# Hybrid GLA and Fourier layer on one core: order of the opening, and the end of the feed-forward half by half

## The diff under test

Four parts. (1) The order of loads: x one tile ahead, the low-rank and q weights before the last four pieces of the modulation weights, k's weights right behind; the row part of the positions is loaded as 2 x 4,096 values and spread over the partitions by a matmul with a 0/1 matrix, where it was loaded with each row repeated over 64 partitions. (2) Maximum, scale and split of the low-rank and q weights run between the pieces of the modulation; the scratch of x's squares moves to another buffer for that. (3) The low-rank product is put on four strips of 32 output rows, the partial sums being added by the decay product, whose weights are stored four times; low-rank and q are taken token block by token block, q's two column tiles from the two rings. (4) At the end squares are summed per half; the gate is multiplied in per half (`gate_y`), and `finish` is one pass that scales and adds to x.

```diff
-    for what in "x0 a0 x1 a1 x2 x3 a2 x4 a3 x5 x6 a4 x7 x8 a5 a6 a7".split():
+    for what in "x0 x1 a0 x2 a1 x3 x4 a2 x5 x6 a3 x7 x8 w0 w1 a4 a5 a6 a7".split():
         n = int(what[1])
-        start.append(("x" if what[0] == "x" else "rows", n))
+        start.append(({"x": "x", "a": "rows", "w": "chunk"}[what[0]], n))
         if what[0] == "a" and n >= 1:
             start.append(("out", n - 1))
...
         if what == "x":
+            if n + 2 < NT:
+                a_keys.append(("pos", n + 2))
             b_keys += [("xT", n, h) for h in range(2)]
         elif what == "rows":
             a_keys.append(ada1[n])
-        else:
+        elif what == "out":
             b_keys.append(("mod", ada1[n]))
-            if n == 5:
-                b_keys.append(("sum", 0))
+            if n == 3:
+                b_keys += [("sum", 0), ("sum", 1)]
...
-    for i in range(G_A):
-        a_keys += z_uses(i)
-        if i == LR:
-            b_keys.append(("sum", 1))
+    for t in range(TB):
+        a_keys += [("z", LR, 0, t), ("z", Q, 0, t)]
+        b_keys += ([("sum", 2)] if t == 1 else []) + [("z", Q, 1, t)]
+    for i in range(Q, G_A):
+        if i > Q:
+            a_keys += z_uses(i)
...
+        row_of = gex[0:2, 0, 0:P]
...
                 if what == "x":
-                    if n % 2 == 1:
-                        load_pos(n)
                     load_x(n)
+                    if n == 0:
+                        sp.dma_start(row_of, a["k_row_of"]).then_inc(s_pos[0], 16)
+                        sp.dma_start(posr, a["k_pos_row"].rearrange("(j r) n -> r j n", r=2)).then_inc(s_pos[0], 16)
+                        sp.dma_start(posc, a["k_pos_col"]).then_inc(s_pos[1], 16)
                 elif what == "rows":
                     load_ada(n)
-                if (what, n) == ("x", NT - 1):
-                    load_chunk(sp, 0)
-            load_chunk(sp, 1)
-            sp.dma_start(ghb[:], a["g_head"][0].rearrange("h v -> (h v)").partition_broadcast(P)).then_inc(s_misc, 16)
+                elif what == "chunk":
+                    load_chunk(sp, n)
+            load_chunk(sp, 2)
             sp.wait_ge(s_wa2, 1)
-            for d in range(2):
-                sp.dma_start(wa2[RANK * d:RANK * d + RANK, 256 * d:256 * d + 256], a["w_a2"][0, d]).then_inc(s_misc, 16)
+            for part_ in range(4):
+                for d in range(2):
+                    r = 2 * RANK * part_ + RANK * d
+                    sp.dma_start(wa2[r:r + RANK, 256 * d:256 * d + 256], a["w_a2"][0, d]).then_inc(s_a2, 16)
             for j in range(NT):
                 x_ready(sp, j)
                 sp.dma_start(xkeep[P * j:P * j + P, :], x1[:, j, :]).then_inc(s_xst, 16)
-            for c in range(2, len(zin)):
+            sp.wait_ge(s_ssq, 2 * NT)
+            sp.dma_start(ghb[:], a["g_head"][0].rearrange("h v -> (h v)").partition_broadcast(P)).then_inc(s_misc, 16)
+            for c in range(3, len(zin)):
...
+            def f_half_mean(j):
+                pool.wait_ge(s_fss, j + 1)
+                step(nc.gpsimd.tensor_scalar(fsm[:, j:j + 1], fss[:, j:j + 1], 1.0 / D, EPS, ALU.mult, ALU.add))
+            def f_rstd(j):
+                pool.wait_ge(s_fss, NT + j + 1)
+                c, late = slice(j, j + 1), slice(NT + j, NT + j + 1)
+                step(nc.gpsimd.tensor_scalar(fss[:, late], fss[:, late], 1.0 / D, fsm[:, c], ALU.mult, ALU.add))
+                power(frs[:, c], fss[:, late], neg[:, 0:1], s_frs)
             for j in range(NT):
-                pool.wait_ge(s_fss, 2 * (j + 1))
-                rstd(frs[:, j:j + 1], fsm[:, j:j + 1], fss[:, 2 * j:2 * j + 2], D, s_frs)
+                f_half_mean(j)
+            for j in range(NT):
+                f_rstd(j)
...
+                    if n == 4:
+                        chunk_high(act, 0)
+                        chunk_high(act, 1)
...
+            def evac_first(t):
+                key = ("z", LR, 0, t)
+                bank = A.take(act, key)
+                nc.scalar.activation(lrS[:, TBW * t:TBW * t + TBW], bank[:, 0:TBW], ACT.Copy,
+                                     scale=wcof[:, LR:LR + 1]).then_inc(A.read(key), 1)
+                for m, ring in enumerate((A, B)):
+                    key = ("z", Q, m, t)
+                    bank = ring.take(act, key)
+                    nc.scalar.activation(qT[:, m, TBW * t:TBW * t + TBW], bank[:, 0:TBW], ACT.Copy,
+                                         scale=wcof[:, Q:Q + 1]).then_inc(ring.read(key), 1)
...
+            for t in range(TB):
+                evac_first(t)
...
-            for j in range(NT):
-                B.wait_read(act, B0 + UB * (NG - 1) + NT + j)
-                squares(acc[j], fss[:, 2 * j:2 * j + 2], s_fss)
+            for n in range(2):
+                for j in range(NT):
+                    B.wait_read(act, B0 + UB * (NG - 1) + NT * n + j)
+                    squares(acc[j][:, 512 * n:512 * n + 512], fss[:, NT * n + j:NT * n + j + 1], s_fss)
...
+            def spread_pos(j):
+                key = ("pos", j)
+                pe.wait_ge(s_pos[0], 32)
+                bank = A.open(pe, key)
+                mm(bank[:], row_of, posr[:, j - 1, :], True, True).then_inc(A.filled(key), 1)
+            spread_pos(1)
             for what, n in start:
                 if what == "x":
+                    if n + 2 < NT:
+                        spread_pos(n + 2)
                     for h in range(2):
                         turn(("xT", n, h), xh[n % 2][:, 512 * h:512 * h + 512], lambda: pe.wait_ge(s_xh, n + 1))
                 elif what == "rows":
                     mod_rows(ada1[n])
-                else:
+                elif what == "out":
                     mod_out(n, ada1[n])
-                    if n == 5:
+                    if n == 3:
                         chunk_total(0)
+                        chunk_total(1)
...
+            def rank_tile(t):
+                key = ("z", LR, 0, t)
+                wh, wl = pair(LR)
+                Hh, Hl = z_block(t)
+                pe.wait_ge(s_tl, 2 * t + 1)
+                bank = A.open(pe, key)
+                terms = [(k, x) for k in range(KT) for x in ((wh, Hh), (wh, Hl), (wl, Hh))]
+                for n, (k, (w, h)) in enumerate(terms):
+                    if n == len(terms) // 2:
+                        pe.wait_ge(s_tl, 2 * t + 2)
+                    r = 2 * RANK * (n % 4)
+                    out = bank[r:r + 2 * RANK, 0:TBW].rearrange("p (j t) -> p j t", j=TB)
+                    ins = nc.tensor.matmul(out, w[:, k, :], h(k), start=n < 4, stop=n >= len(terms) - 4,
+                                           tile_position=(0, r), skip_group_check=True)
+                ins.then_inc(A.filled(key), 1)
+            pe.wait_ge(s_wlo, 1)
+            for t in range(TB):
+                rank_tile(t)
+                if t == 0:
+                    pe.wait_ge(s_wlo, 2)
+                if t == 1:
+                    chunk_total(2)
+                for m, ring in enumerate((A, B)):
+                    key = ("z", Q, m, t)
+                    up_tile(key, 0, Q, m, *z_block(t), ring=ring).then_inc(ring.filled(key), 1)
+            for i in range(Q, G_A):
                 pe.wait_ge(s_wlo, i + 1)
-                for n, key in enumerate(z_uses(i)):
+                for key in z_uses(i) if i > Q else []:
                     if i in TFORM:
                         _, _, m, t = key
-                        if i == LR:
-                            pe.wait_ge(s_tl, 2 * t + 1)
-                            ins = up_tile(key, 0, i, m, *z_block(t), 2 * RANK, lambda: pe.wait_ge(s_tl, 2 * t + 2))
-                        else:
-                            ins = up_tile(key, 0, i, m, *z_block(t))
+                        ins = up_tile(key, 0, i, m, *z_block(t))
                     else:
                         ins = row_tile(A, key, 0, i, range(KT), *z_rows(key[3]), CW)
                     ins.then_inc(A.filled(key), 1)
...
-                dve.wait_ge(s_pos[(j - 1) // 2], 48 if j <= 2 else 32)
-                own.did(V.tensor_tensor(x1[:, j, 0:512], x1[:, j, 0:512], posr[:, j - 1, :], ALU.add))
+                if j == 1:
+                    dve.wait_ge(s_pos[1], 16)
+                bank = A.take(dve, key)
+                V.tensor_tensor(x1[:, j, 0:512], x1[:, j, 0:512], bank[:], ALU.add).then_inc(A.read(key), 1)
...
+                    if n == 3:
+                        for c in range(2):
+                            totals(("sum", c), 1)
+                            chunk_scale(c)
                     if n == 4:
-                        chunk_max(dve, 0)
-                    if n == 6:
-                        totals(("sum", 0), 1)
-                        chunk_scale(0)
+                        for c in range(2):
+                            chunk_low(dve, c)
+                elif what == "chunk":
+                    chunk_max(dve, n)
             finish_gains(0, R_GPM)
-            chunk_low(dve, 0)
```

(96 more changed lines are left out.)

## What the kernel has to compute

```python
x = x_sample + pos_emb_2d          # latent tokens only: [row part (512) | column part (512)], 64 tokens share a row
mod = silu(c) @ w_ada + b_ada      # shift, scale, gate: 6 x 1024 columns
h = rmsnorm(x, g_pre_mix) * (1 + sc_m) + sh_m
z = h @ w_in                       # columns [q 256 | k 256 | v 512 | g 512 | low-rank 2 x 16 | u 512]
la = log_sigmoid(lowrank @ w_a2 + b_a2) / 16           # decays of the attention, both directions
# gated linear attention on q, k, v, la; 2-D Fourier mix on u; y = concat @ w_out
x = x + gt_m * rmsnorm(y, g_post_mix)
h = rmsnorm(x, g_pre_mlp) * (1 + sc_f) + sh_f
f = square(relu(h @ w_fc1)) @ w_fc2                    # 1024 -> 4096 -> 1024
x = x + gt_f * rmsnorm(f, g_post_mlp)
```

## Baseline

| what | value |
|---|---|
| median of 3 runs (all) | 1324.27 us (1325.47, 1324.27, 1312.42) |
| profiled execution: time / span | 1312.15 us / 1310.4 us |
| granted TensorE clock, mean | 0.972 |
| TensorE busy | 1223.2 us (93%) |
| VectorE / ScalarE / GpSimd busy | 676.1 / 417.5 / 212.1 us |
| TensorE busy in 25:50, 50:75, 75:100 us | 17.40, 15.77, 21.71 of 25 us |
| TensorE busy in 1270:1310 us | 24.72 of 40 us |
| DMA share in 25:50, 50:75, 75:100 us | 1.08, 0.90, 0.24 |

### Profiler output for the unedited kernel

How to read it: one execution, slowest core, us unless ns; L and a number is a source line. 1 busy time by engine, 2 the same in 40 slices (tenths; PEclk the granted TensorE clock), 3 DMA queues, 4 the chain that set the end, 5 groups by cost and what they waited for, 6 DMA issues and landing times.

```text
span 1310.4 us, 18938 instructions
## 1 busy us (share of the span) xinstructions
PE 1223.2 (93%) x7485; PEld 714.3 (55%) x7485; DVE 676.1 (52%) x1045; ACT 417.5 (32%) x712; POOL 212.1 (16%) x361
## 2 busy tenths in 40 slices
PE   3689999999878898999999999999999999999995
PEld 2445668878645454566546546446455455455442
DVE  3674585334736665565445454454544545445438
ACT  4554353333544334444203113113113113023013
POOL 1100000112232222211111121121111111111104
PEclk7799999999989999999999999999999999999998
DMA  9932112374221310211201112111121211201003
GB/s 286 333 124 63 33 33 73 117 233 138 85 81 58 120 33 17 81 33 33 65 33 49 49 33 65 33 66 33 33 65 33 65 34 33 65 33 61 5 1 144
DMA packets 73919, 97.25 MB, mean 74 GB/s; under 512 B 3173, under 2 KB 57578, under 8 KB 73834
## 3 DMA queue, kind: packets, MB, share of 16 engines
q1 hardware_dynamic: 73834, 96.04, 22.7%
HBM read 86.33 MB, written 9.70 MB: 73 GB/s over the span
## 4 chain that ended last, share of the span: by engine, by line
PE 58%; DVE 1%; issue 1%; POOL 1%; ACT 1%; POOLq 0%; DVEq 0%; ACTq 0%
PE bank L1287 58%; ACT region L961 1%; DVE region L2313 0%; POOL small L832 0%; DVE region L2289 0%; PE bank L1368 0%; POOL small L781 0%; DVE region L2196 0%; POOL region L889 0%; DVE region L2315 0%; POOL small L830 0%; ACT region L1180 0%; DVE region L2165 0%; DVE region L2128 0%; ACT region L1165 0%
## 5 line engine op out<-in xcount | busy, mean ns | idle before, releaser
L1287 PE MATMUL bank<-whi,region 128*128 128x512 f16 (+1 forms) x1872 | 487.7, 347 | 7.5 <-DVE region L2165 3.3
L1287 PE MATMUL bank<-region,whi 128*128 128x384 f16 (+1 forms) x1776 | 434.7, 327 | 10.6 <-issue 6.8
L1287 PE MATMUL bank<-wlo,region 128*128 128x512 f16 (+1 forms) x936 | 325.0, 347 | 0.0
L1287 PE MATMUL bank<-region,wlo 128*128 128x384 f16 (+1 forms) x888 | 290.3, 327 | 0.0
L1287 PEld LDWEIGHTS bank<-whi,region 128*128 128x128 f16 x1872 | 184.8, 99 | 169.7 <-DVE region L2165 7.5
L1287 PEld LDWEIGHTS bank<-region,whi 128*128 128x128 f16 (+1 forms) x1776 | 173.6, 98 | 127.3 <-issue 8.9
L1287 PE MATMUL bank<-region 128*128 128x384 f16 (+6 forms) x1074 | 168.2, 342 | 15.6 <-DVE region L2180 8.4
L638 ACT ACTIVATE whi<-stage,small 128x2048 f16<-128x2048 f32 (+1 forms) x41 | 80.4, 1961 | 309.4 <-PE bank L1287 291.3
L2289 DVE SCALAR_TENSOR_TENSOR region<-bank,small,region 128x512 f32<-128x512 f32 x126 | 93.4, 749 | 157.0 <-PE bank L1287 156.5
L2216 DVE TENSOR_TENSOR region<-region 128x384 f32<-128x384 f32 x96 | 53.5, 557 | 191.6 <-ACT region L1201 191.6
L1287 PEld LDWEIGHTS bank<-region 128*128 128x128 f16 (+4 forms) x1074 | 102.4, 150 | 75.3 <-issue 18.9
(11 more groups left out here) (164 smaller groups left out, 798.6 us busy)
## 6 DMA issues: line engine op xcount, KB each, us to landing
stage<-in_w_fc SPq DMA_DIRECT2D x32, 1024.0 KB, 5.4
stage<-in_w_ada SPq DMA_DIRECT2D x16, 1024.0 KB, 5.2
region<-in_w_ada SPq DMA_DIRECT2D x8, 1024.0 KB, 11.9
stage<-in_w_in SPq DMA_DIRECT2D x8, 1024.0 KB, 5.7
x_with_position<-region SPq DMA_DIRECT2D x9, 512.0 KB, 5.7
region<-x_with_position SPq DMA_DIRECT2D x9, 512.0 KB, 3.3
out_dram<-region SPq DMA_DIRECT2D x9, 512.0 KB, 2.6
region<-in_x_sample SPq DMA_DIRECT2D x8, 512.0 KB, 10.9
```

Of the source, the lines that this page charges most:

```text
L1287: return nc.tensor.matmul(out, lhsT, rhs, start=start, stop=stop, skip_group_check=True)
```

## Measured

Change in run time: -1.4%.

| | before | after |
|---|---|---|
| median (range, runs) | 1323.08 us (1312.42 to 1325.47, 4) | 1304.43 us (1301.93 to 1307.42, 4) |
| ratio after / before | | 0.9859, 95% interval 0.9816 to 0.9903 |
| profiled execution: time / span | 1312.15 / 1310.4 us | 1303.39 / 1301.6 us |
| granted TensorE clock, mean | 0.972 | 0.970 |

The medians are 18.7 us apart and the two profiles only 8.8 us. The profiled execution of before took 1312.15 us, less than each of its timed runs (1312.42 to 1325.47 us), so the two traces can't hold the whole gain. What they do hold comes first.

A forecast was written before the change was run, and what follows sets the result against it. The prediction took TensorE as the bound except at the opening (loads) and the end (VectorE's evictions and last passes); about 9 us plus about 5 us gave about 14 us, so 1308 us, range 1295 to 1318.

The forecast's parts named there:

- the 13 us between the runs of before: Spread of the times of before, given as ground for the range 1295 to 1318 us around 1308 us.
- Loads as what bounds the opening: Opening: loads fill the queue until the last modulation columns; 2 MB of positions go, 1 MB of q weights come ahead.
- The step: Opening's loads: at about 330 GB/s the low-rank product starts near 63 us, where it was 66.27 us.
- Low-rank and q by block: Opening: three blocks of 8.8 to 11.7 us each; q ends at 97 to 106 us, a gain of 4 to 13 us.
- the lower end of the forecast: End of q in the best case: 63 + 8 + 3 x 8.8 = 97 us.
- the lower of the two figures: A block's 24 narrow low-rank matmuls: 3.9 us at q's pitch, near 1 us if the four strips overlap.
- k's split behind q: After q: k weights are split only after q's last eviction, which exposes about 2 us.
- The opening net: Whole opening: q's gain of 4 to 13 us less about 2 us for k's split, net about 9 us.
- The end: End: last eviction falls from 1300.39 to about 1296 us, five passes (5.2 us) follow; about 5 us gained.

The follow-up runs named there:

- the longer profiled execution of before: The kernel before, run again with no edit for a second profile; profiled execution 1323.27 us, ten runs with median 1327.01 us (1313.23 to 1331.27).
- the opening alone: The changed kernel with the old `finish`, squares and `rstd` at the end; median 1313.67 us against 1328.11, ratio 0.9912 (0.9880 to 0.9944).
- the end alone: The kernel before with only the end's part of the diff; median 1319.40 us against 1328.11, ratio 0.9932 (0.9909 to 0.9955).

## Looking back

### Why the prediction was right, and where it wasn't

**The time was right, the account of it only in part.** Forecast were 1308 us and a gain of about 14 us; measured were 1304.43 us and 18.7 us between the medians. (Taken from the 1324.27 us that were known, 14 us give 1310.)

**Main cause, which the prediction had not named.** The new low-rank product leaves partial sums on 128 rows, and so the decay products that read it work on 128 rows where they had 32. In both profiled executions of more than 1320 us with narrow products, TensorE's granted clock fell to 1.2 GHz during each of the two sets and stayed there for the first 5 us of the k and u products behind them, with TensorE busy all the time. That most executions of the kernel before are of this kind (43 of 48 took 1318 us or more) is judged by their times. Widening these products alone, in the kernel before, with zero weights in the new rows, took 1319.31 us instead of 1327.47 (ratio 0.9952, 0.9928 to 0.9975), and its profile has full clock at both sets. That is 6 to 8 us, the largest single part of the gain, close to the end's 6. Narrowing them again in the changed kernel took 1314.23 us (ratio to before 0.9922 instead of 0.9859), which agrees in size, but its profile shows only about 2 us of it at these products. The prediction read the 13 us between the runs of before as noise. Of the 11.1 us between two profiled executions of before some 8.5 were clock, 7 of them at these products; in the changed kernel's profile the falls at the second set and at q's start are gone, and the one at the first set is half as long.

Laid beside the longer profiled execution of before (1323.27 us), the changed kernel is 10.1 us ahead when q ends, still 10.1 us ahead at the product behind the second set, because the shorter fall and a longer wait for k cancel there, and 19.9 us ahead at the end of its span.

**Loads as what bounds the opening: wrong.** The step said that 1 MB less ahead of the last modulation columns starts the low-rank product 3 us earlier. It started 4.0 us later (70.31 against 66.27 us). The last modulation columns did land earlier, at 48.7 instead of 54.5 us, but the maxima and splits of the two weight chunks now hold VectorE and ScalarE from 50.3 to 58.7 us, in front of the work on the modulation, and the last piece's products came at 58.41 instead of 55.75 us. The other 1.4 us came behind that, where these products also ran at the lower clock (16 in 1.94 us, before in 1.07). That the splits are the reason for the first part is read from the trace; moving them was not tried.

**Low-rank and q by block: right.** q was forecast to end between 97 and 106 us, from a start at 63 us, and ended at 102.2 us, from a start at 70.3 us; from start to end it took 31.9 us where the lower end of the forecast has 34. The four strips overlap: 24 matmuls took 1.2 us, near the lower of the two figures. The Trainium skill says the same in "TensorE: Matmul & The Clock Gate", Part 3 (packing small matmuls): products at different tile positions run concurrently; this trace agrees.

**k's split behind q: mis-sized.** The k weights are now split only behind q's last eviction. Forecast were 2 us of waiting; from q's end to the first k product it was 8.0 us where the kernel before took 4.3, so 3.7 us more. VectorE's part of the split also stands ahead of its decay bias passes, which free the banks of the last decay products. With the split moved ahead of the last block's evictions the distance was 4.0 us.

**The opening net: 9 us forecast.** Beside the execution of before at 1312.15 us it is 3 us. With the opening alone the kernel took 1313.67 against 1328.11 us (ratio 0.9912, 0.9880 to 0.9944), 7 to 16 us; beside most executions that part also gains by the wide decay products. That the sum came near the measured time is partly luck: the late start and the longer wait for k left the opening 6 us short of its forecast, and the clock that the prediction left out gave about as much back.

**The end: right.** With less work on VectorE per tile the last evictions were to fall back to TensorE's pace of 2.59 us, for 5 us. The nine evictions of the last half took 20.7 us instead of 26.4, TensorE's own pace, and one pass less followed. With the end alone the kernel took 1319.40 against 1328.11 us (ratio 0.9932, 0.9909 to 0.9955), which is 6 to 12 us and holds the trace's 6 at its edge.

What stays open: the remainder of the gain beyond these parts, some 2 to 4 us. At q's start, where the new order leaves no pause, the clock doesn't fall any more, which is worth some 1.7 us beside the longer execution. The rest is not assigned; between 300 and 545 us the clock falls here and there in either kernel (granted 0.92 to 0.94), and by different amounts in each execution. Why the clock falls at the narrow products in one execution and not in another isn't shown either.

### What to carry to other kernels

Where the runs of one kernel spread by 1%, profile it twice before calling it noise: the place of the difference may be the very one that a change touches. Compare the granted clock of short stretches, not its mean over the span, behind every run of matmuls that uses few rows and behind every pause, and try widening the former where it costs no time. When loads no longer bound an opening, list what the engines do in order between the last landing and its first use; work that was pulled forward stands there.

### What the runs showed of the hardware

The granted clock fell to its half while TensorE was busy: 6.00 of 6.00 us at 0.50 and at 0.52 behind products on 32 rows, in the kernel before at 1323.27 us. Where the same products, of nearly the same length (4.03 against 4.13 us), ran on 128 rows whose added weights were zero, it was 1.00 in both places. It did not happen in every execution: the kernel before had it in its profile of 1323.27 us and not in that of 1312.15 us. Products on 128 rows did not keep the clock up behind a pause: in the changed kernel, where the first set is held up for 2.9 us, it was 0.57 over 108 to 112 us, and with that pause taken out it was 1.00 over 105 to 115 us.

The Trainium skill, "TensorE: Matmul & The Clock Gate", Part 1 (the HAM clock gate), says that the gate follows how busy the engine has been and that the moment at which it acts varies between executions of one kernel. The variation agrees with these traces. In the execution of 1323.27 us the clock fell at both sets of narrow products although TensorE had been busy without a gap, and there the measurement decides.
